# A layer with 32 experts: w2 loaded from a second queue by a loop of its own

## The diff under test

w2's loads leave SyncE's queue. GpSimd issues them: w2 of expert 0 within its loop over the two halves of the tokens, the others in a loop of its own over the experts, with the same waits on `ye_ps`. SyncE's loop keeps w1 and w3 with their waits, and its written-out first steps fold into the loop.

```diff
@@ block.sync
             sp.wait_ge(proj_ps, 24 + 8)
             sp.dma_start(W1[1], w1[1]).then_inc(w1_in[1], 16)
-            sp.wait_ge(proj_ps, 24 + 8)
-            sp.wait_ge(x1_sq, 1)
-            for j in range(2):
-                sp.dma_start(W2v[:, 2 * j:2 * j + 2, :], w2[0][:, 2 * j:2 * j + 2, :]).then_inc(w2_in[j], 16)
             sp.wait_ge(log_ps, 1)
...
-            def load_w2(e):
-                done = sp.value_load(cums[0:1, bass.ds(e, 1)], min_val=1, max_val=MAX_TILES)
-                sp.wait_ge(ye_ps, done)
-                src = w2[bass.ds(e, 1)].rearrange("e p k n -> (e p) k n")
-                for j in range(2):
-                    sp.dma_start(W2v[:, 2 * j:2 * j + 2, :], src[:, 2 * j:2 * j + 2, :]).then_inc(w2_in[j], 16)
-
-            load_w1(2, 0)
-            load_w2(1)
-            load_w3(2, 0)
-            load_w2(2)
-            load_w1(3, 1)
-            load_w3(3, 1)
-            load_w2(3)
-            with sp.Fori(2, NE // 2) as i:
+            with sp.Fori(1, NE // 2) as i:
                 for b in range(2):
                     load_w1(2 * i + b, b)
                     load_w3(2 * i + b, b)
-                    load_w2(2 * i + b)
@@ block.gpsimd
             for t in range(TT):
                 pool.wait_ge(y_tot, t + 1)
                 rms(st[:, 56 + t:57 + t], st[:, 58 + t:59 + t], D).then_inc(y_rs, 1)
+                if t:
+                    pool.wait_ge(proj_ps, 24 + 8)
+                    for j in range(2):
+                        pool.dma_start(W2v[:, 2 * j:2 * j + 2, :], w2[0][:, 2 * j:2 * j + 2, :]).then_inc(w2_in[j], 16)
                 pool.wait_ge(x1_sq, t + 1)
...
+            pool.wait_ge(route_sb, 1)
+            with pool.Fori(1, NE) as e:
+                done = pool.value_load(cums[0:1, bass.ds(e, 1)], min_val=1, max_val=MAX_TILES)
+                pool.wait_ge(ye_ps, done)
+                src = w2[bass.ds(e, 1)].rearrange("e p k n -> (e p) k n")
+                for j in range(2):
+                    pool.dma_start(W2v[:, 2 * j:2 * j + 2, :], src[:, 2 * j:2 * j + 2, :]).then_inc(w2_in[j], 16)
```

## What the kernel has to compute

```python
def hier_moe(h, w_rg, b_rg, w_re, b_re, w1, w3, w2):
    # top-1 of 4 groups, then top-2 of the 8 experts in it; combine: (tokens, 32) gate weights
    ...
    def block(args):
        t, cw = args
        a = jnp.einsum('td,edf->tef', t, w1)      # w1, w3: (32, 2048, 512)
        b = jnp.einsum('td,edf->tef', t, w3)
        hid = jax.nn.silu(a) * b * cw[:, :, None].astype(t.dtype)
        return jnp.einsum('tef,efd->td', hid, w2) # w2: (32, 512, 2048)
```

## The kernel as it stood

| | |
|---|---|
| median of the runs | 1572.8 us |
| the profiled execution, its own time | 1572.4 us |
| its span in the profile | 1569.9 us |
| PE (matmuls) busy | 1232.9 us, 79% |
| DVE busy | 717.4 us, 46% |
| POOL (GpSimd) busy | 41.4 us, 3% |
| DMA moved | 581.78 MB, mean 371 GB/s |
| chain that ended last: DMA stream<-in_w | 30% |
| L786: busy, and idle before it for DMA stream<-in_w | 310.2 us, 237.5 us |
| loads of 2048 KB (halves of w3 and w2), issue to landing | 128, median 23.6 us |
| loads of 4096 KB (w1), issue to landing | 32, median 31.3 us |

### Profiler output for the unedited kernel

The page is one execution under the profiler, slowest core; times in us unless marked ns, Lnnn a source line. Parts: engine busy times, 40 slices in busy tenths (PEclk is TensorE's granted clock), DMA queues, the critical chain, the costliest instruction groups (busy, mean ns, idle before and its releaser), DMA issues.

```text
span 1569.9 us, 21927 instructions
## 1 busy us (share of the span) xinstructions
PE 1232.9 (79%) x9149; PEld 608.8 (39%) x9150; DVE 717.4 (46%) x941; ACT 169.7 (11%) x433; POOL 41.4 (3%) x67
## 2 busy tenths in 40 slices
PE   4679999998999998857757757757757779799755
PEld 3568644744444454323223223223223233344221
DVE  5773257776585625522422422422422435445425
ACT  3001131221011020000000000000000000000001
POOL 0002000000000001000000000000000000000001
PEclk9889999999999997978888888888888889899887
DMA  9999877787788876999999999999999997888994
GB/s 360 397 397 342 315 304 289 284 315 277 271 308 335 313 335 282 414 426 424 432 426 424 432 427 423 432 426 424 432 426 424 432 425 333 355 346 359 430 428 200
DMA packets 93291, 581.78 MB, mean 371 GB/s; under 512 B 5224, under 2 KB 15744, under 8 KB 55376
## 3 DMA queue, kind: packets, MB, share of 16 engines
q1 hardware_dynamic: 90544, 571.49, 89.3%
q10 hardware_dynamic: 1504, 7.74, 1.2%
q0 software_dynamic: 1216, 2.17, 0.5%
HBM read 579.26 MB, written 2.13 MB: 370 GB/s over the span
## 4 chain that ended last, share of the span: by engine, by line
PE 51%; DMA 33%; DVE 8%; SPq 5%; issue 2%; ACT 1%; POOL 0%; DVEq 0%; ACTq 0%
DMA stream<-in_w 30%; PE ps L786 12%; PE ps L623 11%; PE ps L707 7%; PE ps L750 5%; PE ps L812 5%; PE ps L540 3%; SPq L421 3%; DMA stream<-in_w_ada 3%; PE ps L620 3%; PE ps L756 2%; DVE wk L859 1%; DVE wk L1180 1%; DVE wk L1174 1%; SPq L480 1%
## 5 line engine op out<-in xcount | busy, mean ns | idle before, releaser
L786 PE MATMUL ps<-stream,wk 128*32 128x256 f32 x4608 | 310.2, 436 | 239.1 <-DMA stream<-in_w 237.5
L1137 DVE TENSOR_TENSOR acc<-ps,acc 128x2048 f32<-128x2048 f32 x37 | 84.8, 2292 | 544.7 <-PE ps L756 544.7
L786 PEld LDWEIGHTS ps<-stream,wk 128*32 128x32 f32 x4608 | 177.6, 125 | 385.0 <-issue 316.8
L623 PE MATMUL ps<-stream 128*128 128x512 f32 x448 | 198.9, 598 | 0.0
L812 PE MATMUL ps<-stream,wk 128*32 128x512 f32 x1152 | 131.1, 595 | 16.8 <-DVE wk L1184 16.8
L750 PE MATMUL ps<-resid,wr 128*32 128x512 f32 x592 | 133.8, 1032 | 1.9 <-DVE wr L1124 1.9
L623 PEld LDWEIGHTS ps<-stream 128*128 128x128 f32 x448 | 84.0, 192 | 100.1 <-issue 100.0
L707 PE MATMUL ps<-stream 128*128 128x512 f32 x256 | 110.6, 593 | 3.1 <-ACT stream L1362 1.8
L540 PE MATMUL ps<-stream 128*128 128x256 f32 x448 | 108.9, 409 | 1.8 <-ACT stream L1258 1.8
L540 PEld LDWEIGHTS ps<-stream 128*128 128x128 f32 x448 | 92.5, 208 | 16.4 <-issue 1.9
L756 PE MATMUL ps<-wk,cst 32*128 32x512 f32 x592 | 84.1, 639 | 1.0 <-ACT wk L1406 1.0
(11 more groups left out here) (251 smaller groups left out, 834.8 us busy)
## 6 DMA issues: line engine op xcount, KB each, us to landing
stream<-in_w SPq DMA_DIRECT2D x128, 2048.0 KB, 23.6
stream<-in_w SPq DMA_DIRECT2D x32, 4096.0 KB, 31.3
stream<-in_w_ada SPq DMA_DIRECT2D x96, 1024.0 KB, 8.5
stream<-in_w_in SPq DMA_DIRECT2D x8, 4096.0 KB, 16.6
stream<-in_w_out SPq DMA_DIRECT2D x4, 4096.0 KB, 16.4
stream<-in_w_in SPq DMA_DIRECT2D x3, 3584.0 KB, 20.5
stream<-in_w_in SPq DMA_DIRECT2D x2, 1792.0 KB, 10.4
resid<-in_x ACTq DMA_DIRECT2D x2, 1024.0 KB, 10.1
```

The source lines that it names most:

```text
L623: last = nc.tensor.matmul(bank(fill % 2), hT[:, k, P * half:P * half + P], w[:, k, :], start=(k == 0), stop=(k == KD - 1))
L786: last = nc.tensor.matmul(bank(1)[32 * g:32 * g + 32, 0:256], xe[:, k, :], a13[g // 2][:, k, 256 * (g % 2):256 * (g % 2) + 256], start=(k ...
L1137: V.tensor_tensor(y4, ps[:, b0:b0 + 4, :], y4, ALU.add).then_inc(ysum_sb, 1)
```

## Expected

The 16 DMA engines were taken to set the pace in the expert loop, with TensorE bounding the two-tile stretch. Minus 9 us from less DMA idling, plus 7 at the end, gave minus 2: 1571 us, range 1556 to 1587.

## Measured

Change in run time: +5.1%.

The changed kernel takes 1651.4 us (median of four runs, 1642.9 to 1660.5) against 1572.4 us before (median of four, 1570.0 to 1572.9): a ratio of 1.051, with a 95% interval of 1.046 to 1.055. It is slower by 79 us.

A forecast was written before the change was run, and what follows sets the result against it.

The forecast's parts named there:

- Full DMA engines keep their pace, as no byte is moved away: Expert loop where DMA is full at 427 GB/s: the change moves no byte away, so each expert keeps its 29.5 us.
- w2 shares the engines half and half, and lands after some 19 us: Where experts have two tiles: beside w1 and w3 at an equal share w2 needs about 19 us, against 9.8 alone.
- well under half a share: Strongest way to slower: the new queue gets well under half the bandwidth, w2 lands after 25 us, idle time returns: 1585 us.
- In the stretch that TensorE bounds w2 costs 3 to 4 us an expert: Experts with two tiles: TensorE waits 3 to 4 us for w2 in each of six experts, some 20 us.
- DMA idle time of 25 us is there to be won, and 8 to 10 us of it will be: Two-tile experts, 1290 to 1450 us: about 25 us of DMA idle; w2's waits return most, DMA ends 8 to 10 sooner.
- The end costs 7 us, as w2 takes bandwidth ahead of the last w3: Last expert: w2 takes part of the bandwidth ahead of the last L786, so w3 lands up to 7 us later.
- With more than half of the bytes w2's waits vanish, and the kernel gains up to 19 us: If w2 gets more than half, its waits vanish and the kernel gains up to 19 us, which pulls the range down.
- GpSimd's issues cost next to nothing: Issuing w2's loads from GpSimd: these issues have slack and cost next to nothing.

## Looking back

### Why the prediction was wrong

The prediction was 1571 us (1556 to 1587) with faster as the likeliest side; measured were 1651.4 us, 79 us slower than before.

**The cause.** w2 is the load that TensorE needs next and that has a single buffer, and on a queue of its own it no longer has its place in the order: it shares the DMA engines with w1 and w3 of later experts, which nobody needs yet. The engines serve the two queues packet by packet, and a packet of w2 (8 KB) is a quarter of one of w1 (32 KB) and half of one of w3 (16 KB). In 30 us of the changed kernel the queues moved 470 and 494 packets, but 9.01 and 3.85 MB. So w2 took 21 to 37 us from issue to landing, where 9.8 us are enough alone, and TensorE's waits for it came to 302.5 us, where it had waited 237.5 us for w1 and w3 and none for w2. With w1 and w3 cut into 8 KB rows, four pieces a load, and nothing else changed, the kernel took 1602.2 us: 49 of the 79 us came back by row size alone. With w2 in 16 KB rows (its rows then meet the wrong rows of the hidden layer, so this tells the time only) it took 1598.2 us, with both 1584.8 us. It is not GpSimd's queue: with w2 on ScalarE's hardware queue the kernel took 1656.0 us. The Trainium skill states the rule in "DMA: Bandwidth & Descriptors", section "Queues, rings and completion order": each engine takes turns between its queues a packet at a time. The packet counts of these traces agree, 470 to 494, and 193 to 188 when w2 had the larger rows; a packet in these counts is one whole row of 8 to 32 KB. The same page, under "Issuing engines are not separate DMA queues", says that loads of different issuers end up on the same engines and interleave; the trace agrees, since in those 30 us the two queues' shares of the engines, 70.3% and 30.7%, add up to 101%.

**Step by step.**

- *Full DMA engines keep their pace, as no byte is moved away.* Wrong. With w2 late, a tile ends late, both buffers of w1 and w3 are full by then, and DMA has nothing to do for some us: from 851 to 857 us, as one w2 has just landed late, its share is 0.02. Over the 18 experts with one tile, from tile 4 to tile 22, the rate fell from 427 to 404 GB/s, and they took 29.2 us more; their 226.5 MB need 561 us at 404 GB/s, and they took 558.7 us. The opening up to tile 4 took 30.1 us more, 24.8 of them in tile 1, which TensorE had done in 17.9 us. The prediction had both parts at zero. With equal rows this step did hold: those 18 experts took 524.5 us on two queues and 536.4 us on one, at 422 GB/s on either (on two, part of their bytes had landed in the opening, which took 12.2 us longer). With w2 alone in larger rows it held too, at 428 GB/s.
- *w2 shares the engines half and half, and lands after some 19 us.* This is the step that failed first. The share was set by row size: 30% of the bytes in one long stretch and 25% in another. The rows could be read from the code before the run. The prediction named well under half a share as the way to slower, but priced it only where experts have two tiles, at 1585 us, and not where DMA is full.
- *In the stretch that TensorE bounds w2 costs 3 to 4 us an expert.* Too small even at an equal share. With 8 KB rows throughout, w2's second half landed 20 to 23 us after its issue and two tiles there took 25.1 and 28.0 us in place of 18.0 and 17.9, so 7 to 10 us. That run lost 24 us to the same rows on one queue (1578.3 us). From tile 22 to the last but one it lost 33.6 us, and the last tile gave 11.7 us of it back. The prediction counted the waits and not what stands behind them: around a wait of 7.6 us the granted clock was 0.58, the 16 matmuls behind it took 3.64 us, as long as 32 had needed, and over that stretch such slower matmuls cost 13.2 us beside 22.5 us of added waiting.
- *DMA idle time of 25 us is there to be won, and 8 to 10 us of it will be.* The idle time was real, but it was no reserve: from tile 22 to the last but one it grew from some 24 to some 58 us, and those tiles took 25.8 us more. The sum was off by itself too, as 25 us less the 20 us counted against them are 5 us, not 8 to 10.
- *The end costs 7 us, as w2 takes bandwidth ahead of the last w3.* Not in the changed kernel, where w1 and w3 ran so far ahead that the last tile took 17.9 us (1603.9 to 1621.8) against 30.1 before. The mechanism showed only when w2 had two thirds: there the last tile took 37.9 us, and 30.2 with the same small rows on one queue.
- *With more than half of the bytes w2's waits vanish, and the kernel gains up to 19 us.* Wrong. With two thirds TensorE still waited 61.9 us for w2, and the kernel took 1584.8 us, 0.9% more than before the change.
- *GpSimd's issues cost next to nothing.* Right: 1.4 us for the two, starting 0.6 us after the tile's last matmul, and with ScalarE issuing them the time was 1656.0 us, no better.

What stays open: whether the 24 us that remain at equal share would all go with a w2 that lands in time. The longest landings follow the share (38.0 us with the rows as they are, 24.2 us at half, 19.8 us at two thirds), and the time falls from 1651.4 over 1602.2 to 1584.8 us; but a third beside w1 and half beside w3 gave 1598.2 us, no worse than half beside both, and no run gave w2 its full rate on a queue of its own.

### What to carry to other kernels

One queue that issues loads in the order in which they are needed is also a priority: moving the most urgent load to a second queue takes the waits of others from in front of it, and puts their bytes beside it. Before two queues are set side by side, compare the contiguous row sizes of what they carry, for these set the shares here; if they must share, try the larger rows for the urgent load. Price a late load with the slower matmuls behind the wait, and not by the wait alone. An idle share of DMA in a stretch that another engine bounds is worth having only if the load that ends each step does not slow down for it.

### What was not expected of the hardware

- Packets of 32, 16 and 8 KB are served one for one between two queues, whether these are SyncE's and GpSimd's or SyncE's and ScalarE's: 470 to 494, 160 to 145, 193 to 188.
- Rows of 8 KB in place of 32 and 16 KB lower the rate of one full queue by 1% (427 to 422 GB/s), which made the kernel 0.47% slower.
- At equal share the second half of w2 took 20 and 23 us from issue to landing, though the w1 on the other queue had been issued 11 us before: w2 got 53.5% of the engines and the other queue's backlog 47.7%.
- The last w2 matmuls of a tile, taken right after a wait of 4 to 8 us, needed twice their time, that of the clock's lower level, 1.2 GHz (16 in 3.5 to 3.6 us, where 32 take 3.64 us).
